# A down projection in which four token tiles and twelve channel tiles go by seven quarter products

## The edit

Twelve of the 22 channel tiles are taken in three groups of four (x = 0, 1, 2), each a pair k1 and a pair k2 of tiles. For the four latent token tiles (a first half, tiles 0 and 1, and a second half, tiles 2 and 3), the two column halves and the two pairs, a group's eight quarter products are replaced by seven, of sums and differences of quarters (a Winograd scheme). The context token tile is multiplied plainly, with the weight blocks as they are. The work is a list of items, one weight operand each: T1 to T4 are made by VectorE from blocks, B11, B12, B21 and B22 are blocks as loaded, P1 and P0 are the blocks of the ten plain channel tiles. An item multiplies its operand with 1 to 5 token tiles (six matmuls for each: two channel tiles, three parts). Steps go A A A, B P1 P1, B P1 P1, B P1, D D C D C C, and five P0; the last three P0 go token tile by token tile, each with its end. Activations are summed in place in `ff` (A one sum, B two, D one). PSUM contents are carried between the phases by copies and sums in SBUF after the last T1, B11, T2, P1 and T3 (`down_event`), and at the end each latent tile's first columns are the bank plus a saved partial sum. The diff, cut to its core:

```diff
-DOWN_TILES = [2] + [4] * ((FK - 2) // 4)
-DOWN_FIRST = [sum(DOWN_TILES[:i]) for i in range(len(DOWN_TILES))]
+NS = 3
+PLAIN_PAIRS = [0] + list(range(4 * NS + 2, FK, 2))
+def down_steps():
+    last = len(PLAIN_PAIRS) - 1
+    order = [("A", s) for s in range(NS)]
+    p = 0
+    for s in range(NS):
+        order.append(("B", s))
+        for _ in range((last - p + NS - 2 - s) // (NS - 1 - s) if s < NS - 1 else 1):
+            order.append(("P1", p))
+            p += 1
+    order.append(("D", 0))
+    for s in range(NS - 1):
+        order += [("D", s + 1), ("C", s)]
+    order.append(("C", NS - 1))
+    return order + [("P0", p) for p in range(last + 1)]
+DOWN_STEPS = down_steps()
+DOWN_KINDS = dict(A=("T1", "B11"), B=("T2", "B22"), D=("B12", "T3"), C=("B21", "T4"), P1=("P1",), P0=("P0",))
+DOWN_ITEMS = [(kind, j, x) for j, (step, x) in enumerate(DOWN_STEPS) for kind in DOWN_KINDS[step]]
+DOWN_TAIL = len(DOWN_ITEMS) - 3
+DOWN_SUMS = [i for i, (kind, _, _) in enumerate(DOWN_ITEMS) if kind[0] == "T"]
+DOWN_ADDS = [j for j, (step, _) in enumerate(DOWN_STEPS) if step in ("A", "B", "D")]
...
+BX, BY, BZ, BT = (0, 1), (2, 3), (5, 6), (7, 4)
+FIRST_HALF, SECOND_HALF, FIFTH = (0, 128), (256, 384), (512,)
+def down_targets(kind):
+    both = lambda banks, columns: list(zip(banks, columns))
+    c0, c1 = [(BT[0], 512)], [(BT[1], 512)]
+    return dict(T1=both(BY, SECOND_HALF), B11=both(BX, FIRST_HALF) + c0,
+                T2=both(BY, FIRST_HALF), B22=both(BZ, SECOND_HALF) + c1,
+                B12=c1, T3=both(BY, SECOND_HALF),
+                B21=both(BX, FIRST_HALF) + c0, T4=both(BZ, SECOND_HALF),
+                P1=both(BZ, FIRST_HALF) + both(BX, SECOND_HALF) + c1,
+                P0=both(BX, FIRST_HALF) + both(BZ, SECOND_HALF) + c0)[kind]
...
+    started = set()
+    for i, (kind, j, x) in enumerate(DOWN_ITEMS[:DOWN_TAIL]):
+        new = j not in started
+        started.add(j)
+        if new and j + 2 < len(DOWN_STEPS):
+            plan.append(("das", j + 2))
+        if i and i + 3 < len(DOWN_ITEMS):
+            plan.append(("dws", i + 3))
+        if new and j + 2 < len(DOWN_STEPS):
+            plan.append(("da", j + 2))
+        if i and i + 3 < len(DOWN_ITEMS):
+            plan.append(("dw", i + 3))
+        if i == DOWN_TAIL - 1:
+            plan.append(("da", len(DOWN_STEPS) - 1))
+        plan.append(("dp", i))
+        for name in ("T1", "B11", "T2", "P1", "B12", "T3"):
+            if i == last_item(name):
+                plan.append(("dev", name))
+    for t in range(TT):
+        plan.append(("dtile", t))
+        if t:
+            plan.append(("final", t - 1))
+    plan.append(("final", TT - 1))
...
+        def down_rows(j):
+            k1, k2 = down_tiles(*DOWN_STEPS[j])
+            o = 2 * (j % 4)
+            spans = dict(A=((k1, 0, T),), B=((k1, 0, 512), (k2, 512, T)), D=((k1, 256, T),), C=((k2, 0, T),),
+                         P1=((k1, 0, T),), P0=((k1, 0, T),))[DOWN_STEPS[j][0]]
+            return [(ff[:, k:k + 2, c0:c1], h_hi[:, o:o + 2, c0:c1], h_lo[:, o:o + 2, c0:c1]) for k, c0, c1 in spans]
...
+            def load_down(i):
+                if not down_place(i):
+                    return
+                if i >= BLOCKS_HELD:
+                    sp.wait_ge(lo_done, SPLIT0 + i - 2)
+                sp.dma_start(raw[:, down_slot(i), :], a["w_blocks"][STORED_AT[down_place(i)]]).then_inc(raw_in[down_slot(i)], 16)
...
+            def down_hi(i):
+                if DOWN_ITEMS[i][0][0] == "T":
+                    act.wait_ge(fs_done, WSUM0 + DOWN_SUMS.index(i) + 1)
                 else:
-                    wait_release(act, BLOCK_OF[UNIT_OF[("down", divmod(o - 2, 6))], 0])
-                act.wait_ge(fff, 4 * ((k0 + kc - 1) // 2))
-                o2 = 4 * (o % 2)
-                for k, n in ((0, kc // 2), (kc // 2, kc - kc // 2)):
-                    nc.scalar.activation(h_hi[:, o2 + k:o2 + k + n, :], ff[:, k0 + k:k0 + k + n, :],
-                                         ACT.Copy).then_inc(ffs_hi, 1)
+                    down_landed(act, i)
+                if i < BLOCKS_HELD:
+                    act.wait_ge(fp_done, U0 + (2, 4, 6, 7)[i])
+                else:
+                    act.wait_ge(gemm_done, GEMM0 + i - BLOCKS_HELD + 1)
+                nc.scalar.activation(w_hi[:, down_slot(i), :], down_source(i), ACT.Copy).then_inc(hi_done, 1)
+            def down_rows_hi(j):
+                if j in DOWN_ADDS:
+                    act.wait_ge(ts_done, ASUM0 + DOWN_ADDS.index(j) + 1)
+                else:
+                    first = down_tiles(*DOWN_STEPS[j])[0]
+                    if first:
+                        act.wait_ge(fff, 2 * first)
+                    act.wait_ge(dve_drain, drains("V", gid("fu", 0, 1, 1)))
+                if j < 4:
+                    act.wait_ge(fp_done, U0 + (4, 4, 6, 6)[j])
+                else:
+                    act.wait_ge(gemm_done, GEMM0 + 1 + max(i for i, x in enumerate(DOWN_ITEMS) if x[1] == j - 4))
+                for rows, hi, _ in down_rows(j):
+                    ins = nc.scalar.activation(hi, rows, ACT.Copy)
+                ins.then_inc(ffs_hi, 1)
+            def square(v, col, done, count):
+                nc.scalar.activation(yb_junk[:, :], v, ACT.Square, accum_out=small[:, col:col + 1]).then_inc(done, 1)
+                act.wait_ge(done, count)
+            def down_event(name):
+                if name == "T1":
+                    act.wait_ge(gemm_done, GEMM0 + last_item("T1") + 1)
+                    nc.scalar.activation(hs5[:, :, :], ps[:, BY[0]:BY[1] + 1, :], ACT.Copy).then_inc(fsnap, 1)
+                elif name == "B11":
+                    act.wait_ge(gemm_done, GEMM0 + last_item("B11") + 1)
+                    nc.scalar.activation(m1s[:, :, :], ps[:, BX[0]:BX[1] + 1, :], ACT.Copy).then_inc(fsnap, 1)
+                elif name == "P1":
+                    act.wait_ge(gemm_done, GEMM0 + last_item("P1") + 1)
+                    nc.scalar.activation(xs[:, :, :], ps[:, BX[0]:BX[1] + 1, :], ACT.Copy).then_inc(fsnap, 1)
+                    act.wait_ge(fm, WT + 2)
+                    for t in range(2):
+                        square(y1[:, t, :], 24 + t, z0_sq, t + 1)
+                elif name == "B12":
+                    act.wait_ge(gemm_done, GEMM0 + last_item("B12") + 1)
+                    square(ps[:, BT[1], :], 24 + CH, z0_sq, 3)
+                elif name == "T3":
+                    act.wait_ge(fm, WT + 4)
+                    for t in range(2):
+                        square(y1[:, 2 + t, :], 26 + t, z0_sq, 4 + t)
...
+            def down_sum(i):
+                kind, _, x = DOWN_ITEMS[i]
+                if kind[0] != "T":
+                    return
+                other = i + (1 if kind in ("T1", "T2") else -1)
+                own = raw[:, down_slot(i), :]
+                down_landed(dve, other)
+                v = tc[:, x, :]
+                r = raw[:, down_slot(other), :]
+                if kind == "T1":
+                    down_landed(dve, i)
+                    dve.wait_ge(fp_done, U0 + (3, 5, 7, 7)[x])
+                    ins = nc.vector.tensor_tensor(v, own, r, ALU.subtract)
+                elif kind == "T3":
+                    down_landed(dve, i)
+                    ins = nc.vector.tensor_tensor(own, own, r, ALU.subtract)
+                else:
+                    ins = nc.vector.tensor_tensor(v, r, v, ALU.subtract)
+                ins.then_inc(fs_done, 1)
+            def down_add(j):
+                step, x = DOWN_STEPS[j]
+                if j not in DOWN_ADDS:
+                    return
+                k1, k2 = down_tiles(step, x)
+                dve.wait_ge(fff, 2 * k2)
+                a11, a21 = [ff[:, k1:k1 + 2, c:c + 256] for c in (0, 256)]
+                a12, a22 = [ff[:, k2:k2 + 2, c:c + 256] for c in (0, 256)]
+                if step == "A":
+                    ins = nc.vector.tensor_tensor(a21, a21, a22, ALU.add)
+                elif step == "B":
+                    link(nc.vector.tensor_tensor(a11, a21, a11, ALU.subtract))
+                    ins = nc.vector.tensor_tensor(a21, a12, a11, ALU.subtract)
+                else:
+                    ins = nc.vector.tensor_tensor(a21, a22, a11, ALU.subtract)
+                ins.then_inc(ts_done, 1)
+            def down_lo(i):
+                s = down_slot(i)
+                dve.wait_ge(hi_done, SPLIT0 + i + 1)
+                nc.vector.tensor_tensor(w_lo[:, s, :], down_source(i), w_hi[:, s, :].bitcast(F32),
+                                        ALU.subtract).then_inc(lo_done, 1)
+            def down_rows_lo(j):
+                dve.wait_ge(ffs_hi, j + 1)
+                for rows, hi, lo in down_rows(j):
+                    ins = nc.vector.tensor_tensor(lo, rows, hi.bitcast(F32), ALU.subtract)
+                ins.then_inc(ffs_lo, 1)
+            def gained(v, src, cnd, c):
+                return nc.vector.tensor_tensor(v, src, g2[:, cnd, c * 512:(c + 1) * 512], ALU.mult)
...
```

(125 more changed lines are left out.)

214 lines of the change are left out of this document (95 added, 119 removed).

## The computation

```python
h2 = rmsnorm(x, P['g_pre_ffn'][l]) * (1 + scale2) + shift2
ff = (jax.nn.silu(h2 @ P['w_ffn_gate'][l]) * (h2 @ P['w_ffn_up'][l])) @ P['w_ffn_down'][l]
x = x + gate2 * rmsnorm(ff, P['g_post_ffn'][l])
```

## Baseline

| | us |
|---|---|
| median of 3 runs | 1119.45 |
| lowest, highest | 1118.81, 1119.93 |
| the profiled execution | 1117.99 |
| its span | 1116.2 |
| TensorE (PE) busy in the span | 1095.2 (98%) |
| VectorE (DVE) busy | 812.2 (73%) |
| ScalarE (ACT) busy | 530.6 (48%) |
| GpSimd (POOL) busy | 89.8 (8%) |
| mean granted TensorE clock | 0.998 of full speed |

### One profiled run, no edit

The page is one execution under the profiler, slowest core; times in us unless marked ns, Lnnn a source line. Parts: engine busy times, 40 slices in busy tenths (PEclk is TensorE's granted clock), DMA queues, the critical chain, the costliest instruction groups (busy, mean ns, idle before and its releaser), DMA issues.

```text
span 1116.2 us, 18505 instructions
## 1 busy us (share of the span) xinstructions
PE 1095.2 (98%) x7088; PEld 1029.1 (92%) x7088; DVE 812.2 (73%) x1446; ACT 530.6 (48%) x1004; POOL 89.8 (8%) x149
## 2 busy tenths in 40 slices
PE   6999999999999999999999999999999999999997
PEld 4799998789999999999999988999999999988886
DVE  5748987869878788886778647999987777633434
ACT  5534453535444336655653248555555555433431
POOL 2052322000000021010000012000000000000002
PEclk9999999999999999999999999999999999999999
DMA  9675662453721203444266345134322332424112
GB/s 367 236 238 162 187 191 75 135 168 99 68 62 40 69 27 100 159 143 152 77 208 218 99 151 170 59 131 145 120 77 77 119 108 77 132 70 175 57 38 95
DMA packets 42918, 141.78 MB, mean 127 GB/s; under 512 B 9392, under 2 KB 10960, under 8 KB 41168
## 3 DMA queue, kind: packets, MB, share of 16 engines
q1 hardware_dynamic: 38752, 131.64, 37.0%
q0 software_dynamic: 4080, 8.97, 2.5%
HBM read 127.93 MB, written 12.60 MB: 126 GB/s over the span
## 4 chain that ended last, share of the span: by engine, by line
PE 67%; DVE 0%; ACT 0%; issue 0%; POOLq 0%; POOL 0%; ACTq 0%
PE ps L2414 22%; PE ps L2415 22%; PE ps L2416 22%; PE ps L2800 0%; PE ps L2773 0%; PE ps L2606 0%; PE ps L2604 0%; ACT h L1674 0%; DVE bo_lo L1790 0%; DVE x L2393 0%; ACT bo_hi L1322 0%; DVE h_lo L2384 0%; ACT yb_junk L1344 0%; DVE x L2397 0%; ACT tmp_sb L1618 0%
## 5 line engine op out<-in xcount | busy, mean ns | idle before, releaser
L2416 PE MATMUL ps<-h_hi,w_lo 128*128 128x320 f32 x880 | 271.9, 309 | 0.0
L2415 PE MATMUL ps<-h_lo,w_hi 128*128 128x320 f32 x688 | 212.6, 309 | 0.0
L2414 PE MATMUL ps<-h_hi,w_hi 128*128 128x320 f32 x624 | 195.5, 313 | 0.1
L2416 PEld LDWEIGHTS ps<-h_hi,w_lo 128*128 128x128 f32 x880 | 165.2, 188 | 0.0
L2414 PE MATMUL ps<-w_hi,h_hi 128*128 128x512 f32 x418 | 164.8, 394 | 0.0
L2416 PE MATMUL ps<-w_hi,h_lo 128*128 128x512 f32 x418 | 162.8, 390 | 0.0
L2415 PE MATMUL ps<-w_lo,h_hi 128*128 128x512 f32 x418 | 162.8, 389 | 0.0
L2415 PEld LDWEIGHTS ps<-h_lo,w_hi 128*128 128x128 f32 x688 | 129.2, 188 | 0.1
L1699 DVE TENSOR_TENSOR w_lo<-raw,w_hi 128x1024 fp32r<-128x1024 f32 x85 | 102.6, 1221 | 32.3 <-ACT w_hi L1239 31.3
L1239 ACT ACTIVATE w_hi<-raw 128x1024 fp32r<-128x1024 f32 x85 | 88.3, 1054 | 69.3 <-PE ps L2416 62.9
L2414 PE MATMUL ps<-h_hi,w_lo 128*128 128x320 f32 x384 | 119.1, 310 | 0.0
(11 more groups left out here) (314 smaller groups left out, 2126.4 us busy)
## 6 DMA issues: line engine op xcount, KB each, us to landing
raw<-in_w_blocks SPq DMA_DIRECT2D x182, 512.0 KB, 3.9
ada<-in_w_first SPq DMA_DIRECT2D x8, 1024.0 KB, 20.0
gdram<-stage SPq DMA_DIRECT2D x8, 640.0 KB, 6.9
gt<-gdram SPq DMA_DIRECT2D x8, 640.0 KB, 4.8
xline<-x SPq DMA_DIRECT2D x5, 512.0 KB, 5.1
x<-xline SPq DMA_DIRECT2D x5, 512.0 KB, 7.7
xt<-in_x_sample SPq DMA_DIRECT2D x4, 512.0 KB, 5.7
condr<-in_cond_rows POOLq DMA_DIRECT2D x2, 1024.0 KB, 7.9
```

The source lines that it names most:

```text
L2414: nc.tensor.matmul(dst, wh, xh, start=first, stop=False, skip_group_check=resumed)
L2415: nc.tensor.matmul(dst, wh, xl, start=False, stop=False, skip_group_check=resumed)
L2416: return nc.tensor.matmul(dst, wl, xh, start=False, stop=last, skip_group_check=resumed)
```

## Expected

TensorE was taken to bound the kernel where the change acts: 8.1 us saved, minus 3, 1 and 1.3 us, gives 2.8 us gained, from 1119.45 to 1116.6 us, with a range of 1112.3 to 1120.0 us.

## On the chip

The edit hardly moved the run time (+0.34%).

The changed kernel takes 1122.83 us (median of 7 runs, 1122.22 to 1123.75) against 1119.52 us of the kernel before in the same measurement (7 runs, 1118.16 to 1120.04): a ratio of 1.0034 with a 95% interval of 1.0023 to 1.0044. It is slower by about 3.3 us.

What follows compares the result with a forecast made beforehand.

Steps and rivals of the forecast that it cites:

- TensorE saves 36 matmuls, 8.1 us.: Three groups of four channel tiles: 18 token-tile products instead of 20 each, saving 36 of 660 matmuls at 0.225 us, 8.1 us.
- Splits and sums cost what the rows before show, over 100 us of VectorE in 141.: Added work: weight splits 22 to 34 (1.22 and 1.05 us each), twelve block sums about the same, twelve activation sums about 0.7.
- Mostly that hides, since operands are made three items ahead.: Most added VectorE and ScalarE work was to hide behind TensorE, except behind the last P1 item.
- the way to slower: A and B steps: VectorE needs 5.8 to 6.5 of 6.8 us; half a microsecond lost in 17 steps, 1122 us; slower 0.14.
- 3 us of stall at the second T3.: Behind the last P1 item, the second T3's operand comes after about 8.4 us, TensorE needs it after 5.4; 3 us stall.
- 1 us behind the last T3.: Behind the last T3, sums and squares again precede operands: 1 us of stall.
- 1.3 us at the end for the addition of tile 3.: At the end VectorE adds tile 3 to x between the last tile's product and its own addition: two operations, 1.3 us.

## Afterwards

### Why the prediction was wrong

The prediction was 1116.6 us, between 1112.3 and 1120.0 us, and faster as the likeliest outcome. Measured were 1122.83 us, 3.3 us slower than the kernel before, and outside the range.

**The main cause: the order, more than the amount, of the work that the change puts on VectorE and ScalarE.** TensorE does 36 matmuls fewer, worth 8.1 us, and inside the down projection waits for 7.6 us instead, so that the stage takes 149.1 us against 149.6. 2.0 us more are lost ahead of its first matmul and 1.8 us behind its last. With the same work, and only the steps of VectorE and ScalarE issued in another order (the sums of activations a step earlier, the block of sums, squares and products behind the last P1 two items later, the first operands behind the copies that free the wide unit's PSUM banks, the addition of tile 3 ahead of the last tile's product), the kernel took 1115.11 us, a ratio of 0.9968 (0.9957 to 0.9979) to the kernel before, where the change alone has 1.0034. Not all of it is order: in that kernel the down projection still takes 145.8 us, 4.3 us over the 141.5 us of its matmuls, with 3.3 us of waits of TensorE in it, and no run here regained these. The largest part alone: the sums of activations issued one step earlier brought 1119.42 us, a ratio of 1.0004, and shortened the down projection from 149.1 to 146.0 us; leaving them out altogether brought 1118.33 us, another 1.1 us.

Step by step:

- *TensorE saves 36 matmuls, 8.1 us.* Right: 660 matmuls took 149.6 us, 0.227 us each.
- *Splits and sums cost what the rows before show, over 100 us of VectorE in 141.* Right: 1.22 us for a weight split or a sum of blocks, 0.69 for a sum of activations; VectorE is busy for 107 us in the 149 us of the stage.
- *"Mostly that hides, since operands are made three items ahead."* This is the step that failed. In the A and B steps the prediction set 5.8 to 6.5 us of VectorE's busy time against 6.8 us of TensorE and took it for hidden. But VectorE takes its list in order, and behind three of the four sums of activations here its next piece of work is the rest of those same rows, for which ScalarE must first make its rounded copy: sum 0.7 us, copy 1.27 us, and VectorE idle for 1.3 to 1.4 us; behind a sum of weights 1.1 us. One of each in a step adds some 2.5 us of standing still, and 6 us of work become more than 8. TensorE waited three times here, 0.57, 2.44 and 0.94 us, while VectorE was idle for 5.5 of 27.2 us. With the sums a step earlier the 4.3 us that VectorE stood behind ScalarE's copies of activations went to nothing, and TensorE's waits of 0.57 and 2.44 us with them. The prediction named these steps as the way to slower, with half a microsecond lost in each of 17 steps and 1122 us as its time. That this is near the 1122.83 us measured is luck: the place was right, but the loss was not spread, it came in four waits and at the two ends, and the hand-overs were not in it.
- *3 us of stall at the second T3.* Right, and for the reason given: 2.46 us of wait, 2.8 us in all; with the block of sums, squares and products behind the last P1 issued two items later two waits of 0.44 and 0.35 us came in its place, and the kernel took 1120.59 us, a ratio of 1.0015. (The parts listed for when the operand comes, 4.3, 1.2, 1.4 and 1.2 us, add up to 8.1 us and not to 8.4, which would have made this 2.7 us.)
- *1 us behind the last T3.* Did not come: TensorE has no wait after 1052.13 us.
- *1.3 us at the end for the addition of tile 3.* 1.8 us: VectorE's first addition of the last tile starts 2.17 us after the start of that tile's product, against 0.97 before, which is 1.2 us; the span ends 0.5 us later behind the last addition (3.1 us against 2.5), not explained; with tile 3's addition issued ahead of the last tile's product it ends 2.6 us behind it. The rows of the changed kernel's end, VectorE alone:

```profile
1114.55 0.69 DVE L1956 TENSOR_TENSOR yb<-ps,g 128x512 f32<-128x512 f32 x1 [0.92 <-ACT yb_junk L1395]
1115.27 0.75 DVE L2643 SCALAR_TENSOR_TENSOR x<-y,small,x 128x512 f32<-128x512 f32 x1
1115.94 0.75 DVE L2647 SCALAR_TENSOR_TENSOR x<-yb,small,x 128x512 f32<-128x512 f32 x1
1116.72 0.75 DVE L2643 SCALAR_TENSOR_TENSOR x<-y,small,x 128x512 f32<-128x512 f32 x1
```

- *The start of the stage.* Missing from the sum, and 2.0 us. ScalarE waits in order for VectorE's first sum of weights (idle until 956.93 us) while two snapshots of PSUM banks are due behind it, and TensorE stands for 1.16 and 0.36 us until they are made. ScalarE in the changed kernel:

```profile
956.93 1.06 ACT L1374 ACTIVATE w_hi<-tc 128x1024 fp32r<-128x1024 f32 x1 [4.44 <-DVE tc L1914]
957.89 0.74 ACT L1519 ACTIVATE snap<-ps 128x320 f32<-128x320 f32 x2
959.88 1.27 ACT L1390 ACTIVATE h_hi<-ff 128x1280 fp32r<-128x1280 f32 x1 [1.24 <-DVE ff L1932]
961.06 1.04 ACT L1374 ACTIVATE w_hi<-raw 128x1024 fp32r<-128x1024 f32 x1
962.01 0.42 ACT L1519 ACTIVATE snap<-ps 128x320 f32<-128x320 f32 x1
```

The first snapshot of the two at 957.89 us could have begun at about 955.6 us: with the sum of weights issued behind it, it began at 955.56 us. With the first operands and these snapshots in an order that suits TensorE the stage starts as early as before, but 2.0 us of waits in the A steps take its place, so this part is not regained by order alone.

The terms that were missing or too small: about 4.9 us for the A and B waits, 2.0 us at the start, 0.5 us at the end; too large were 1 us behind the last T3 and 0.2 us at the second T3. The difference is 6.2 us, and the prediction missed by 6.2 us.

### What to carry to other kernels

When work is moved onto engines that feed TensorE, busy time against TensorE's time is not enough: walk their queues in program order and add, for every operand that goes from one engine to another and back, the time in which the first one stands still (here 1.1 to 1.4 us, as long as the other's instruction). A result that another engine must transform is to be issued at least one step ahead of the instruction that takes it back. Keep what frees a buffer that TensorE waits for ahead of what makes operands for later.

### What the runs showed of the hardware

**The granted clock fell once behind a wait of TensorE.** In the profile of the kernel without the sums of activations, windows around its wait of 2.47 us (us; busy us of PE, PEld, DVE, ACT, POOL; clock; DMA):

```profile
1041.50:1044.60 3.10, 0.71 (x4) 0.25 (x2) 3.10 (x4) 2.48 (x3) 0.00 (x0) 1.00 0.00 0
...
1045.50:1048.80 3.30, 3.30 (x9) 2.57 (x8) 3.04 (x4) 1.60 (x2) 0.00 (x0) 0.50 0.85 252
```

The granted clock was at its upper level through the wait, fell to 0.50 (1.2 of 2.4 GHz) about 0.7 us after TensorE had started again, and was back 3.3 us later; nine matmuls fit in where 14 do at the upper level. Behind waits of 2.4 to 3.1 us in the other profiles it did not fall. Between 265 and 275 us it fell in four of the seven profiles, the changed kernel's among them and not that of before, and both of these have a wait of 0.9 to 1.0 us there. So such a fall comes in some executions only, and is part of the spread: with the sums a step earlier, three executions with a mean granted clock of 0.999 took 1117.4 to 1118.1 us, six at 0.996 or 0.997 took 1119.0 to 1120.7 us, and one at 0.993 took 1122.3 us. What sets it off was not looked into. It may also come more often in the changed kernel: its seven executions all have a mean granted clock of 0.995 or 0.996, and 25 later ones of the kernel before have 0.997 to 1.000. What this is worth in the 3.3 us was not separated; the distances behind the copy, which add up to 3.2 us, have no fall in them before TensorE's last matmul in either profile.

**Two operands in SBUF on VectorE slow GpSimd.** GpSimd's small instructions at the end took 0.68 and 0.98 us instead of 0.27 and 0.54 us when VectorE was at a product or sum with both large operands in SBUF: the first beside `yb<-yb,g`, where the kernel before had `yb<-ps,g`, the second beside `x<-y,small,x`. GpSimd in the changed kernel for tile 3 and for the last tile:

```profile
1111.62 0.68 POOL L1333 TENSOR_SCALAR small<-small 128x1 f32<-128x1 f32 x1 [2.31 <-ACT yb_junk L1395]
1112.39 0.98 POOL L1334 TENSOR_TENSOR small<-small,neghalf 128x1 f32<-128x1 f32 x1
...
1114.59 0.26 POOL L1333 TENSOR_SCALAR small<-small 128x1 f32<-128x1 f32 x1 [0.92 <-ACT yb_junk L1395]
1114.93 0.54 POOL L1334 TENSOR_TENSOR small<-small,neghalf 128x1 f32<-128x1 f32 x1
```

VectorE's product of tile 3 ran from 1111.48 to 1112.17 us, and GpSimd's first instruction, started at 1111.62, ended at 1112.30. The second, started at 1112.39, ended at 1113.37, while VectorE's sums ran from 1112.21 to 1112.96 and from 1112.88 to 1113.63 us. The Trainium skill, page "SBUF — State Buffer", section "A bandwidth-pool intuition that's wrong (but worth ruling out)", says that of GpSimd and an operation of VectorE that uses two ports one fully blocks the other, until shortly after VectorE's end. The trace agrees for the first instruction, which ended 0.13 us after the product; the second ended 0.41 us after the first of the two sums, with the next one already running. It costs nothing in the changed kernel: VectorE did not wait for GpSimd there, and the last tile's product reads PSUM.
